# Order of the x phase, of the output units and of three subtractions in a gated two-branch block on 8 cores

**Profile.** The page is one execution under the profiler, slowest core; times in us unless marked ns, Lnnn a source line. Parts: engine busy times, 40 slices in busy tenths (PEclk is TensorE's granted clock), DMA queues, the critical chain, the costliest instruction groups (busy, mean ns, idle before and its releaser), DMA issues.

```text
span 650.1 us, 10300 instructions; the slowest of 8 cores (609.7 to 650.1 us)
## 1 busy us (share of the span) xinstructions
PE 624.6 (96%) x4328; PEld 574.6 (88%) x4328; DVE 290.4 (45%) x471; ACT 201.6 (31%) x310; POOL 150.1 (23%) x142
## 2 busy tenths in 40 slices
PE   1999999999999999999999999999999998999995
PEld 1878898787999988899988799999899998999984
DVE  3768452644222323332231442257437646556652
ACT  4725213313110202120010320036565445544422
POOL 0000006533230121440030501010028994000000
PEclk9999999999999999999999999999999998999999
DMA  7721004001200101010011010076555554555641
GB/s 225 235 77 55 1 25 169 2 1 67 65 1 2 66 0 66 31 36 1 19 48 65 1 66 1 1 279 209 193 163 173 170 182 156 177 180 166 201 184 65
DMA packets 20566, 62.08 MB, mean 95 GB/s; under 512 B 2082, under 2 KB 4130, under 8 KB 20514
## 3 DMA queue, kind: packets, MB, share of 16 engines
q1 hardware_dynamic: 20226, 60.84, 28.5%
q10 hardware_dynamic: 288, 0.52, 0.2%
HBM read 60.31 MB, written 1.05 MB: 94 GB/s over the span
## 4 chain that ended last, share of the span: by engine, by line
PE 88%; POOL 6%; DMA 2%; issue 2%; ACT 1%; DVE 1%; SPq 0%; POOLq 0%; DVEq 0%; ACTq 0%
PE bank L1356 15%; PE bank L1358 15%; PE bank L1357 15%; PE bank L1346 8%; PE bank L1345 8%; PE bank L1347 8%; PE bank L1422 4%; PE bank L1397 4%; PE bank L1405 2%; POOL core_m L974 1%; DMA first_raw<-w_first 1%; POOL core_yb L980 1%; PE bank L1290 1%; PE bank L1292 1%; PE bank L1291 1%
## 5 line engine op out<-in xcount | busy, mean ns | idle before, releaser
L1356 PE MATMUL bank<-first_x_r,first_w_hi_r 128*128 128x256 f32 (+1 forms) x480 | 166.2, 346 | 16.1 <-DVE first_w_lo_r L737 13.1
L1358 PE MATMUL bank<-first_x_r,first_w_lo_r 128*128 128x256 f32 (+1 forms) x480 | 157.3, 328 | 0.7 <-issue 0.7
L1357 PE MATMUL bank<-first_x_r,first_w_hi_r 128*128 128x256 f32 (+1 forms) x480 | 157.1, 327 | 0.0
L1345 PE MATMUL bank<-first_w_hi_r,first_x_r 128*128 128x256 f32 x448 | 133.2, 297 | 0.0
L1346 PE MATMUL bank<-first_w_lo_r,first_x_r 128*128 128x256 f32 x448 | 126.7, 283 | 0.0
L1347 PE MATMUL bank<-first_w_hi_r,first_x_r 128*128 128x256 f32 x448 | 126.7, 283 | 0.0
L1356 PEld LDWEIGHTS bank<-first_x_r,first_w_hi_r 128*128 128x128 f32 x480 | 91.7, 191 | 27.9 <-DVE first_w_lo_r L737 13.1
L1357 PEld LDWEIGHTS bank<-first_x_r,first_w_hi_r 128*128 128x128 f32 x480 | 91.8, 191 | 10.2 <-issue 3.6
L1358 PEld LDWEIGHTS bank<-first_x_r,first_w_lo_r 128*128 128x128 f32 x480 | 91.5, 191 | 9.0 <-issue 1.1
L866 ACT ACTIVATE core_a<-bank 128x512 f32<-128x512 f32 (+2 forms) x40 | 19.6, 490 | 254.5 <-PE bank L1397 254.5
L1346 PEld LDWEIGHTS bank<-first_w_lo_r,first_x_r 128*128 128x128 f32 x448 | 85.9, 192 | 3.5 <-issue 3.3
(11 more groups left out here) (151 smaller groups left out, 950.3 us busy)
## 6 DMA issues: line engine op xcount, KB each, us to landing
first_raw<-w_all SPq DMA_DIRECT2D x56, 512.0 KB, 4.3
core_raw<-w_all SPq DMA_DIRECT2D x36, 512.0 KB, 4.3
core_x_raw<-xT SPq DMA_DIRECT2D x8, 512.0 KB, 9.3
first_x_raw<-xT SPq DMA_DIRECT2D x4, 512.0 KB, 10.8
first_raw<-w_first SPq DMA_DIRECT2D x4, 512.0 KB, 11.3
core_x_raw<-xT SPq DMA_DIRECT2D x4, 256.0 KB, 3.0
core_u<-x_rows SPq DMA_DIRECT2D x2, 512.0 KB, 6.7
core_w_s<-w_s SPq DMA_DIRECT2D x1, 512.0 KB, 7.8
```

The source lines that it names most:

```text
L1345: pe.matmul(by_tile(out), x_hi, hi, start=start, stop=False)
L1356: pe.matmul(place, w_hi, hi, start=start, stop=False)
L1357: pe.matmul(place, w_hi, lo, start=False, stop=False)
L1358: ins = pe.matmul(place, w_lo, hi, start=False, stop=stop)
```

**Starting point.**

| | value |
|---|---|
| time, median of 3 runs (lowest to highest) | 653.84 us (650.56 to 655.78) |
| the profiled execution | 651.89 us, span 650.1 us on core 2 |
| spans of cores 0 to 7 | 635.5, 611.6, 650.1, 628.8, 630.1, 614.5, 609.7, 638.8 us |
| busy on core 2: TensorE, VectorE, ScalarE, GpSimd | 624.6 (96%), 290.4 (45%), 201.6 (31%), 150.1 us (23%) |
| lo part of a 128x1024 block, mean | VectorE 1.32 us (line 1064), GpSimd 2.39 us (line 950) |

**Task.**

```python
D_MODEL, SEQ, CHUNK, A_GROUPS, B_HEADS, Q_BLOCK = 1024, 2048, 128, 8, 8, 128

def reference(x, norm_in, w_in, norm_v, w_s, b_s, w_o_gmlp, w_o_sb, w_out, norm_final):
    h = rms_norm(x, norm_in)                                    # over 1024 channels
    u_a, v_a, z_a, q_b, k_b, v_b, z_b, gate_a, gate_b = split(h @ w_in)   # nine blocks, 1024 wide each
    u_a = gelu(u_a)
    v_a = rms_norm(gelu(v_a), norm_v)
    y_a = u_a * (tril(w_s) @ v_a + b_s) * silu(z_a)             # within chunks of 128 positions, by group
    # stick-breaking attention, strictly causal, 8 heads of 128:
    # A[t,s] = sigmoid(z_ts) * prod_(s<j<t) (1 - sigmoid(z_tj)),  z = q.k / sqrt(128)
    y_b = stick_breaking_attention(q_b, k_b, v_b) * silu(z_b)
    merged = sigmoid(gate_a) * (y_a @ w_o_gmlp) + sigmoid(gate_b) * (y_b @ w_o_sb)
    return rms_norm(x + merged @ w_out, norm_final)
```

**Change tried.** Five things are changed. One-tile cores split part i of the next run of x beside this run's matmuls, in another order of sums, roots and evacuations, and their sums of squares are added on GpSimd in place of VectorE. ScalarE waits for the sum of the run before only ahead of its square, not ahead of the hi parts. On pair cores, in the first run, one part of x and the evacuations of the first keys come before the fourth values job. The lo parts of ya go from GpSimd to VectorE. In the output product the units may be split one unit further ahead, and the left half's residuals stand between the right half's units.

```diff
--- before.py
+++ after.py
@@ -230,7 +230,7 @@
                 ev += mm + [("split", w[2]), ("split", w[3])] * (t == 0) + [("ss", t)]
                 ev += v[0] + x[0] + [("root", t)] + splits
                 if t == 0:
-                    ev += v[1] + v[2] + v[3] + scaled + x[1] + read[0] + read[1] + read[2] + x[2] + read[3]
+                    ev += v[1] + v[2] + x[1] + scaled + v[3] + read[0] + read[1] + x[2] + read[2] + read[3]
                 elif last and len(tiles) < 3:
                     ev += scaled + v[1] + read[0] + read[1]
                 else:
@@ -240,12 +240,11 @@
                 for i in range(len(tiles) if t else 3, PARTS):
                     ev += x[i]
             else:
-                half = len(mm) // 2
                 if t == 0:
-                    ev += mm
+                    ev += mm + [("ss", t)] + x[0] + x[1] + [("root", t)] + x[2] + x[3]
                 else:
-                    ev += mm[:half] + before + mm[half:] + [("vturn", 0, t - 1)]
-                ev += [("ss", t)] + x[0] + [("root", t)] + splits + x[1] + x[2] + x[3]
+                    ev += x[0] + mm[:2] + before + mm[2:4] + [("ss", t)] + x[1] + mm[4:6] + [("root", t)] + splits
+                    ev += x[2] + [("vturn", 0, t - 1)] + mm[6:] + x[3]
                 before = scaled
         return [] if self.pair else before
 
@@ -307,9 +306,10 @@
         units = [self.weight(OUT + i, self.split_own) for i in eight]
         self.out_w = units[0]
         ev += [("mm", self.job("out", i, units[i], (0, self.nt)), 0) for i in range(PARTS)]
-        ev += [("residual", 0, r) for r in range(self.nt)]
         for r in range(self.nt):
-            ev += [("mm", self.job("out", i, units[i], (r, r + 1)), 0) for i in range(PARTS, KT)]
+            right = [("mm", self.job("out", i, units[i], (r, r + 1)), 0) for i in range(PARTS, KT)]
+            left = [("residual", 0, tile) for tile in range(self.nt)] if r == 0 else []
+            ev += right[:1] + left[:1] + right[1:2] + left[1:2] + right[2:3] + left[2:] + right[3:]
             ev += [("residual", 1, r), ("final", r)]
 
     def count(self):
@@ -491,7 +491,10 @@
         trigger = self.first_job[w] if self.jobs[j][0] == "out" else min(self.first_job[w] + 1, self.last_job[w])
         if event[2] or w < self.x_weights or j != trigger:
             return range(0)
-        if w >= self.late_w:
+        if w >= self.out_w:
+
+            upto = w + len(self.raw_late) - 2 - behind
+        elif w >= self.late_w:
 
             upto = w + max(1, min(len(self.raw_late) - 3, w - self.late_w + 2) - behind)
         elif self.pair:
@@ -823,6 +826,22 @@
     return part * CHUNK_K, a, b, raw
 
 
+def add_square(eng, plan, m, s, c):
+
+    (t, part), (a, b) = plan.chunks[c], plan.runs[plan.chunks[c][0]]
+    width = (b - a) * P
+    total = m.square_sum[t][:, 0:CHUNK_K * width]
+    if part:
+        eng.wait_ge(s.act_squared, c + 1)
+        if part > 1:
+            eng.wait_ge(s.squares_added, t * PARTS + part - 1)
+        eng.tensor_tensor(total, total, m.squares[(t * (PARTS - 1) + part - 1) % 2][:, 0:CHUNK_K * width], ALU.add)\
+            .then_inc(s.squares_added, 1)
+    if part == PARTS - 1:
+        eng.wait_ge(s.squares_added, (t + 1) * PARTS - 1)
+        eng.tensor_tensor(total[:, 0:width], total[:, 0:width], total[:, width:2 * width], ALU.add).then_inc(s.squares_added, 1)
+
+
 def scalar_program(act, plan, m, s, out):
     nb = len(plan.blocks)
 
@@ -839,9 +858,10 @@
     def split_x(c):
         t, part = plan.chunks[c]
         if part == 0:
-            act.wait_ge(s.sums_done, t)
+            act.wait_ge(s.sums_done, 1)
             if plan.staged_over[t] is not None:
                 act.wait_ge(s.x_lo_done, plan.staged_over[t] + 1)
+                act.wait_ge(s.act_squared, plan.staged_over[t] + 1)
         k0, a, b, raw = chunk_views(plan, m, c)
         act.wait_ge(s.x_loaded[plan.x_sem[c]], 16 * plan.x_loads[c])
         for k in range(CHUNK_K):
@@ -849,6 +869,7 @@
                                  ACT.Copy, scale=m.gain_in[:, k0 + k:k0 + k + 1])
         ins.then_inc(s.x_hi_done, 1)
         if part == 0:
+            act.wait_ge(s.sums_done, t)
             place = m.square_sum[t]
         else:
             n = t * (PARTS - 1) + part - 1
@@ -983,7 +1004,10 @@
     pool.wait_ge(s.ones_set, 3)
     done = plan.shown
     for e in plan.events:
-        if e[0] == "split":
+        if e[0] == "x":
+            if e[1] >= PARTS and not plan.pair:
+                add_square(pool, plan, m, s, e[1])
+        elif e[0] == "split":
             if e[1] >= plan.x_weights:
                 rest_of_split(e[1])
         elif e[0] == "ss":
@@ -1016,11 +1040,6 @@
             pool.wait_ge(s.gated, KT)
             part = slot["u"][:, groups, r * P:(r + 1) * P]
             pool.tensor_tensor(part, part, slot["h"][:, groups, r * P:(r + 1) * P], ALU.mult).then_inc(s.ya_done, 1)
-        elif e[0] == "ya" and plan.split_own:
-            groups = slice(e[1] * KT // 2, (e[1] + 1) * KT // 2)
-            pool.wait_ge(s.ya_hi_done, e[1] + 1)
-            pool.tensor_tensor(m.slot_r["u"][:, groups], slot["u"][:, groups], m.slot_r["h"][:, groups].bitcast(F32), ALU.subtract)\
-                .then_inc(s.ya_lo_done, 1)
         elif e[0] == "yb" and plan.split_own:
             i = e[1]
             pool.wait_ge(s.yb_hi_done, i + 1)
@@ -1045,17 +1064,8 @@
                 at = (plan.tiles[0] - a) * P
                 ins = dve.tensor_scalar(m.xg[:, k0 + k], raw[:, k * width + at:k * width + at + P], gain, None, ALU.mult)
         ins.then_inc(s.x_lo_done, 1)
-        t, part = plan.chunks[c]
-        if part:
-            total = m.square_sum[t][:, 0:CHUNK_K * width]
-            dve.wait_ge(s.act_squared, c + 1)
-            if part > 1:
-                dve.wait_ge(s.squares_added, t * PARTS + part - 1)
-            dve.tensor_tensor(total, total, m.squares[(t * (PARTS - 1) + part - 1) % 2][:, 0:CHUNK_K * width], ALU.add)\
-                .then_inc(s.squares_added, 1)
-        if part == PARTS - 1:
-            dve.wait_ge(s.squares_added, (t + 1) * PARTS - 1)
-            dve.tensor_tensor(total[:, 0:width], total[:, 0:width], total[:, width:2 * width], ALU.add).then_inc(s.squares_added, 1)
+        if plan.pair:
+            add_square(dve, plan, m, s, c)
 
     def rest_of_split(i):
         w = plan.split_weights[i]
@@ -1219,6 +1229,11 @@
             dve.wait_ge(s.v_squared, 2 * plan.nt)
             dve.scalar_tensor_tensor(m.sums_v[:, 0:plan.nt], m.sums_v[:, 0:plan.nt], EPS, m.sums_v[:, plan.nt:2 * plan.nt],
                                      ALU.add, ALU.add).then_inc(s.v_mean_done, 1)
+        elif e[0] == "ya" and plan.split_own:
+            groups = slice(e[1] * KT // 2, (e[1] + 1) * KT // 2)
+            dve.wait_ge(s.ya_hi_done, e[1] + 1)
+            dve.tensor_tensor(m.slot_r["u"][:, groups], slot["u"][:, groups], m.slot_r["h"][:, groups].bitcast(F32), ALU.subtract)\
+                .then_inc(s.ya_lo_done, 1)
         elif e[0] == "m" and plan.split_own:
             i = e[1]
             dve.wait_ge(s.m_hi_done, i + 1)
```

**Predicted.** Core 2 was taken to set the time, its TensorE busy 624.6 of 650.1 us. Removing two waits, 1.6 + 1.9 = 3.5 us, from 653.84 us gave 650.3 us, range 646 to 655 us.

**Effect.** The edit saved 0.86% of the run time.

The changed kernel took 646.59 us (median of 10 runs) beside 652.27 us for the kernel before in the same sessions: a ratio of 0.9914, with a 95% interval of 0.9893 to 0.9936. By the ratio that is 5.6 us less, 4.2 to 7.0 us by the interval. The profiled execution took 647.22 us.

A forecast was written before the change was run, and what follows sets the result against it.

The forecast's parts named there:

- Core 2 decides: Whole kernel: core 2 sets the time, next core ends 11.3 us earlier; one-tile cores 0 and 1 stay hidden within 14 us.
- The first run of x: Core 2, first run of x: spread of roots one values job earlier removes TensorE's 1.6 us wait on first keys' evacuation.
- The wait on a ga evacuation: Core 2, evacuation starting at 544.63 us: moving ya lo parts off GpSimd removes TensorE's 1.9 us wait.
- GpSimd's backlog: Chain to the late evacuation: moving two ya lo parts of 2.37 us to VectorE ends GpSimd's backlog some 4.7 us earlier.
- The output units and the tail: Core 2, output product: no TensorE wait there, so that part brings nothing; the tail behind the last matmul stays.
- The strongest way to be slower: VectorE, awaiting ScalarE's ya hi part, holds evacuations too long, twice some 4 us: about 661 us; slower by over 1% 0.06.

**Why the prediction named the right two waits and made their sum too small.**

**The main cause.** The kernel became 5.6 us faster because two waits of TensorE on core 2, the core that ends last, went away: one in the first run of x and one while the ga evacuations stood behind GpSimd. With only the two edits that reach them, the pair cores' new order in the first run of x and the lo parts of ya on VectorE, the time fell to 0.9927 of before (0.9902 to 0.9952); the whole change gave 0.9914 (0.9893 to 0.9936). All other parts work on cores that end earlier, or change nothing that core 2's traces show.

It was predicted that both waits would go, for 1.6 + 1.9 = 3.5 us less than a starting time of 653.84 us, so 650.3 us. The measured 646.59 us stands near the lower end of the stated range of 646 to 655 us. Of the 3.7 us between the two, 1.6 us come from the starting time, which was 652.27 us over ten runs, and 2.1 us from a sum that was too small.

**Core 2 decides: held.** It was said that the two cores with one tile each (0 and 1) may gain or lose within 14 us unseen. Over the executions, core 0's median span went from 633.9 to 639.1 us: the new order with the sums on GpSimd made it about 5 us longer, and core 2, at 645.0 us, still ends 6 us later. Core 7, whose waits of 1.6 us on the first keys and of 2.6 us on a weight of the output product are both gone, went from 638.7 to 632.2 us, and that does not show in the time either.

**The first run of x, sized at 1.6 us: measured 2.1 us.** It was said that moving the spread of the roots, and the evacuation of the first keys behind it, ahead of one values job would end the wait for that evacuation. The mechanism was as said: the spread came 2.9 us earlier in the run, VectorE did a part of x in its former idle time (5.84 us before the spread), and the first keys' bank was free in time. With that order as the only change, the stretch from the first to the second sum of squares fell from 26.23 to 24.13 us. The mis-sized step is the term of the sum: the wait that the profile lists (1.6 us) was taken for all that the late evacuation cost. The next run's matmuls begin 1.76 us sooner after the sum, and then take 0.34 us less: before, the first one behind the wait took 0.1 us longer to be followed by the next, and they paused a little at the third and fourth part of x, whose lo parts VectorE made late for the same reason.

**The wait on a ga evacuation, sized at 1.9 us: measured 2.0 us, and 1.5 us more in the profiled execution of before.** It was said that this evacuation was late because GpSimd was behind, and that taking the lo parts of ya from GpSimd would end the wait. The chain was as said, with links on ScalarE and VectorE between that the prediction did not name: GpSimd late with yb, ScalarE held on its hi part for 3.95 us, VectorE held on a weight's lo part behind ScalarE, and the bank free too late. With those lo parts on VectorE as the only change, the wait was gone and the stretch from the fourth mix to the first right residual was 132.64 us; with the lo parts back on GpSimd in the changed kernel it was 134.64 us. That is the 2.0 us. The Trainium skill's page "PSUM — Partial Sum Buffer", section "Engine vs sequencer instructions", calls the queues of ScalarE, VectorE and GpSimd strict FIFO; the trace agrees, with those 3.95 us behind which a weight's hi part stood.

What the sum left out could be read in the trace before: in its profiled execution the granted clock behind this wait was 0.50, the lower of the two levels (1.2 GHz), from 546 to 548 us, and matmuls of 256 columns started 0.21 us apart instead of 0.12. That made the stretch 136.29 us and not the 134.6 to 134.8 us of the executions that had the same wait at full clock, about 1.5 us more. The page "TensorE: Matmul & The Clock Gate" of the Trainium skill, section "Wait — 56ns, not 53.3ns?", gives a start-to-start time of the columns divided by 1.2 GHz at the low level, which is 213 ns for 256 columns by an estimate from it; the trace agrees with 0.21 us. At the high level its rule of columns over 2.4 GHz and 2.5 ns more makes 109 ns, again an estimate, and the trace has 0.12 us, which decides.

**GpSimd's backlog, to end 4.7 us earlier: 3.0 us.** ScalarE's last hi part of yb, which waits for GpSimd, began 39.74 us after the fourth mix before and 36.73 us after it with the change. GpSimd lost two subtracts of about 2.4 us, but more of its short operations ran long beside VectorE's subtracts, 1.7 us instead of 0.74. The Trainium skill's page "SBUF — State Buffer", section "SBUF: two separate sides", says that a VectorE operation with two SBUF inputs and a GpSimd operation that reads SBUF take a shared pair of ports by an exclusive lock; these two durations of one operation agree with that. 3.0 us was still more than the wait needed.

**The output units and the tail: held.** It was said that the new order in the output product brings core 2 nothing and that the tail stays. With only the two edits on core 2's waits, and the output product left as it was, the stretch from the fourth mix to the first right residual was 132.63 us, with the whole change 132.64 us; the 12 us behind it stayed.

**The strongest way to be slower did not come.** It was that VectorE, waiting in order for ScalarE's hi part of ya, would hold evacuations longer than three banks can cover, twice some 4 us (which would make nearer 662 than the stated 661 us, and no row was given for the 4 us). VectorE does wait there, and its subtracts took 1.55 and 1.51 us, against the 1.3 us assumed:

```profile
517.18 1.55 DVE L1235 TENSOR_TENSOR core_u_r<-core_u,core_h_r 128x1024 fp32r<-128x1024 f32 x1 [3.32 <-ACT core_h_r L937]
...
525.55 1.51 DVE L1235 TENSOR_TENSOR core_u_r<-core_u,core_h_r 128x1024 fp32r<-128x1024 f32 x1 [1.43 <-ACT core_h_r L937]
```

VectorE's idle times of 3.32 and 1.43 us before them cost TensorE nothing: its list of waits shows none there.

**What stays open.** The two waits make 2.1 + 2.0 = 4.1 us by their length, just below the interval of 4.2 to 7.0 us. Core 2's mean granted clock was 0.9963 over 45 executions of before and 0.9978 over 12 of after; if all of that were matmuls at half clock, 0.0015 of 650 us would make about 1.0 us, an estimate. The mean has to be read with care, since it also counts the stretch behind the last matmul: in the profiled execution of after the last matmul began at 638.47 us and the clock was 0.50 from 642 to 646 us, and nowhere lower before that, so behind its mean of 0.997 there is no slow matmul. The spans bear the estimate out all the same. Among executions whose mean clock was 0.998 or more, core 2's median span was 649.5 us in 18 of before and 644.9 us in 8 of after, 4.6 us apart; over all of these executions it was 650.9 and 645.0 us, 5.9 us apart. So about 1 us of the gain goes with the clock.

Why the clock falls less often is not settled. Of the five profiled executions that had the ga wait or its filling, one showed the half clock behind it. When extra matmuls filled the idle time the mean stayed at 0.9962, but a small rise could not have shown. With the lo parts of ya on VectorE as the only change the mean was 0.9964, with the order of the first run of x as the only change 0.9963, and with the two edits together 0.9972 over six executions, which is not clear of their scatter (0.996 to 0.998). So it is not shown that the ga wait is what brings the clock down.

**What to carry to other kernels.**

Price a wait by start-to-start times across the whole stretch, and not by the idle time in the list of waits: here small pauses later in the first run of x went away with the wait, which made 1.6 us into 2.1 us. Look at where in the span a low clock lies before it is counted as a cost, and at more than one execution. When a bottleneck engine waits for an evacuation, follow the in-order queues back past the engine that the profile names; here the cure was to take work off the third engine in the row. With a different program on each core, look first at how long before the last core each of the others ends, since here a loss of 5 us on one core and a gain of 6 us on another did not show in the time.

**What the runs showed of the hardware beyond that.**

The same wait of 1.8 to 1.9 us was followed by half the granted clock in one profiled execution and by the full clock in three others, so one profile can overstate or hide that cost; here by 1.5 us. In the first run of x an idle time of 1.6 us had no lower clock behind it. In every profiled execution core 2's clock fell to half a few us behind the last matmul, which lowers the core's mean clock though no matmul is left to be slowed.

One GpSimd operation of 128x256 took 0.74 or 1.7 us. In the trace of the kernel before, between 512 and 541 us, all eight that took 1.7 us began while VectorE subtracted one 128x1024 SBUF tensor from another, and all thirteen of 0.74 us began with no such subtract running.
